# Hidden block of the last expert step transposed one projection earlier, and value columns computed token-major

**Trace summary.** The page is one execution under the profiler, slowest core; times in us unless marked ns, Lnnn a source line. Parts: engine busy times, 40 slices in busy tenths (PEclk is TensorE's granted clock), DMA queues, the critical chain, the costliest instruction groups (busy, mean ns, idle before and its releaser), DMA issues.

```text
span 1859.7 us, 29640 instructions
## 1 busy us (share of the span) xinstructions
PE 1825.2 (98%) x10921; PEld 1588.7 (85%) x10925; DVE 1464.5 (79%) x1697; ACT 1177.4 (63%) x1448; POOL 45.2 (2%) x15
## 2 busy tenths in 40 slices
PE   8999999999999999999999999999999999999995
PEld 7999998999989999996888888888888888888884
DVE  5685577544567665768999989999999999999998
ACT  6554444444447444445777787787787877777874
POOL 0000000000000000000101001000010010100100
PEclk9999999999999999999999999999999999999998
DMA  9444445555537333455999999999999999999994
GB/s 384 182 159 137 163 178 182 183 192 190 180 136 269 140 139 137 160 201 192 370 375 350 380 350 375 371 342 385 372 352 379 346 377 375 335 387 368 361 368 172
DMA packets 71870, 511.07 MB, mean 275 GB/s; under 512 B 8064, under 2 KB 8192, under 8 KB 10880
## 3 DMA queue, kind: packets, MB, share of 16 engines
q1 hardware_dynamic: 68944, 498.10, 70.9%
q10 hardware_dynamic: 1280, 6.32, 0.9%
q0 software_dynamic: 1584, 5.77, 0.9%
HBM read 508.06 MB, written 2.10 MB: 274 GB/s over the span
## 4 chain that ended last, share of the span: by engine, by line
PE 95%; DVE 3%; DMA 1%; ACT 1%; issue 0%; SPq 0%; DVEq 0%
PE PS L375 19%; PE PS L377 18%; PE PS L376 18%; PE PS L361 11%; PE PS L362 10%; PE PS L363 10%; PE PS L805 1%; DMA raw<-wstream 1%; PE PS L531 1%; PE PS L563 1%; PE PS L546 1%; DVE X L1260 0%; PE PS L846 0%; PE PS L847 0%; PE PS L541 0%; DVE bst L1230 0%
## 5 line engine op out<-in xcount | busy, mean ns | idle before, releaser
L1205 DVE TENSOR_TENSOR w_lo<-raw,w_hi 128x1024 fp32r<-128x1024 f32 x471 | 575.7, 1222 | 229.9 <-ACT w_hi L892 229.0
L892 ACT ACTIVATE w_hi<-raw 128x1024 fp32r<-128x1024 f32 x471 | 499.1, 1060 | 282.2 <-PE PS L377 210.1
L1208 DVE TENSOR_TENSOR w_lo<-raw,w_hi 128x1024 fp32r<-128x1024 f32 x471 | 574.0, 1219 | 0.0
L893 ACT ACTIVATE w_hi<-raw 128x1024 fp32r<-128x1024 f32 x471 | 493.1, 1047 | 0.0
L361 PE MATMUL PS<-xT_hi,w_hi 128*128 128x256 f32 x1408 | 404.2, 287 | 0.2 <-DVE w_lo L1208 0.2
L362 PE MATMUL PS<-xT_lo,w_hi 128*128 128x256 f32 x1408 | 398.2, 283 | 0.0
L363 PE MATMUL PS<-xT_hi,w_lo 128*128 128x256 f32 x1408 | 398.2, 283 | 0.0
L375 PE MATMUL PS<-w_hi,xT_hi 128*128 128x512 f32 x896 | 355.0, 396 | 1.5 <-DVE xT_lo L1677 1.5
L377 PE MATMUL PS<-w_hi,xT_lo 128*128 128x512 f32 x896 | 349.5, 390 | 0.0
L376 PE MATMUL PS<-w_lo,xT_hi 128*128 128x512 f32 x896 | 348.9, 389 | 0.0
L361 PEld LDWEIGHTS PS<-xT_hi,w_hi 128*128 128x128 f32 x1408 | 269.6, 192 | 10.3 <-issue 8.2
(11 more groups left out here) (266 smaller groups left out, 1429.8 us busy)
## 6 DMA issues: line engine op xcount, KB each, us to landing
raw<-wstream SPq DMA_DIRECT2D x472, 1024.0 KB, 6.7
soft<-ln ACTq DMA_DIRECT2D x4, 1024.0 KB, 5.6
X<-x SPq DMA_DIRECT2D x1, 1024.0 KB, 4.9
x_rows<-X ACTq DMA_DIRECT2D x1, 1024.0 KB, 5.0
out<-X ACTq DMA_DIRECT2D x2, 512.0 KB, 3.7
cst<-consts SPq DMA_DIRECT2D x1, 910.0 KB, 10.5
sm<-small SPq DMA_DIRECT2D x1, 729.0 KB, 12.3
rg<-constb SPq DMA_DIRECT2D x1, 337.0 KB, 10.9
```

Of the source, the lines that this page charges most:

```text
L892: activate(w_hi[:, at % RING, 0:SUB // 2], src[:, 0:SUB // 2], ACT.Copy).then_inc(half_done, 1)
L893: activate(w_hi[:, at % RING, SUB // 2:SUB], src[:, SUB // 2:SUB], ACT.Copy).then_inc(hi_done, 1)
L1205: v.tensor_tensor(w_lo[:, at % RING, 0:SUB // 2], src[:, 0:SUB // 2], w_hi[:, at % RING, 0:SUB // 2], ALU.subtract)
L1208: v.tensor_tensor(w_lo[:, at % RING, SUB // 2:SUB], src[:, SUB // 2:SUB], w_hi[:, at % RING, SUB // 2:SUB], ALU.subtract).then_inc(lo_done, 1)
```

**Starting point.**

| | before |
|---|---|
| median of 3 runs | 1862.42 us (1861.42 to 1862.79) |
| profiled execution | 1861.52 us, span 1859.7 us |
| TensorE matmul busy | 1825.2 us, 98% of the span, 10921 instructions |
| VectorE busy | 1464.5 us, 79% |
| ScalarE busy | 1177.4 us, 63% |
| chain that ended last | TensorE 95%, VectorE 3%, DMA 1%, ScalarE 1% |
| granted TensorE clock, mean | 0.996 |
| mixer and dense stage, 50 to 400 us | TensorE 349.67, VectorE 224.30, ScalarE 161.57 us busy, 170 GB/s |
| expert stage, 1100 to 1200 us | TensorE 99.38, VectorE 91.87, ScalarE 79.44 us busy, 367 GB/s |

**Task.**

```python
def token_mixer(x, w_in, ...):
    hcat = x @ w_in
    (q, kv, ngate, cb, cc, ch, rq, rk, rv, rg, mgate) = jnp.split(hcat, split_points(), axis=-1)
    kv = kv.reshape(b, t, 3, 2, NSA_KV_GROUPS, HEAD_DIM)   # [compressed, selected, window] x [key, value]
    ...
    y_a = nsa_attention(q, k_cmp, v_cmp, kv[:, :, 1, 0], kv[:, :, 1, 1], kv[:, :, 2, 0], kv[:, :, 2, 1], nsa_g)
    y_b = short_conv(cb, cc, ch, conv_w)
    o_r = retention(rq, rk, rv.reshape(b, t, RET_HEADS, RET_HEAD_DIM))
    ...
    return jnp.sum(gates * proj, axis=2) @ w_out

def moe_swiglu(x, w_router, w_gate, w_up, w_down):
    logits = (x @ w_router).astype(jnp.float32)
    top_v, top_i = lax.top_k(logits, TOP_K)
    ...
    for e in range(N_EXPERTS):
        out = out + combine[..., e:e + 1] * swiglu(x, w_gate[e], w_up[e], w_down[e])
    return out
```

**Change tried.** In the expert stage the hidden values of an item's last block are transposed between the two halves of the down projection before (`ahead`), and their high and low parts go to a place of their own (`hL_hi`, `hL_lo`, in the unused half of `xT`). For this the last pass of each engine's loop over the blocks is written out. ScalarE and VectorE make these parts ahead of the last split of that block. VectorE adds the first two scattered outputs after the split of piece 5 of an item instead of before it. In the mixer the three value units are computed with tokens on the partitions (`tm_unit`), with the columns of the keys and values of the attention regrouped on the host; the transposes of the values and the copies behind them are dropped.

```diff
@@ -76,6 +76,7 @@
+TOKEN_UNITS = (4, 16, 17)
...
@@ -361,6 +363,19 @@
+                return last
+
+            def tm_unit(bank, slot, middle=None):
+
+                for t in range(TT):
+                    if t and middle:
+                        middle()
+                    o, tok = PS[:, bank, t * T:(t + 1) * T], slice(t * P, (t + 1) * P)
+                    for k in range(DK):
+                        at = slice(k * 2 * P, (k + 1) * 2 * P)
+                        mm(o, xT_hi[:, k, tok], w_hi[:, slot, at], start=(k == 0), stop=False)
+                        mm(o, xT_hi[:, k, tok], w_lo[:, slot, at], start=False, stop=False)
+                        last = mm(o, xT_lo[:, k, tok], w_hi[:, slot, at], start=False, stop=(k == DK - 1))
                 return last
 
...
@@ -445,6 +460,9 @@
+                    if u in TOKEN_UNITS:
+                        tm_unit(PA[u % 2], (base + s) % RING, lambda: attention_between(s)).then_inc(sub_used, 1)
+                        return
                     fm_unit(PA[u % 2], (base + s) % RING, (0,) if u == 5 else (0, 1), xT_hi, xT_lo, DK, 2 * P,
...
@@ -463,13 +481,8 @@
-                def values_to_tokens():
+                def gates_to_tokens():
                     pe.wait_ge(act_free, unit_count(NU - 1, "act") * l + unit_count(5, "act"))
-                    pe.wait_ge(dve_free, unit_count(NU - 1, "dve") * l + unit_count(4, "dve"))
-                    for a in range(2):
-                        for t in range(TT):
-                            nc.tensor.transpose(PS[:, TB + 1, (2 * a + t) * P:(2 * a + t + 1) * P],
-                                                vT[:, a, t * P:(t + 1) * P], ident)
                     for t in range(TT):
                         last = nc.tensor.transpose(PS[:, TB, t * 24:(t + 1) * 24], ngT[:, t * P:(t + 1) * P],
                                                    ident[0:24, 0:24])
...
@@ -570,15 +583,6 @@
-                def ret_values(t):
-                    if t == 0:
-                        pe.wait_ge(act_free, unit_count(NU - 1, "act") * l + unit_count(U_RV + 1, "act"))
-                    else:
-                        pe.wait_ge(rv_rdy, TT * l + t)
-                    for h in range(RH):
-                        last = nc.tensor.transpose(PS[:, MB, h * P:(h + 1) * P], rvT[:, h, t * P:(t + 1) * P], ident)
-                    last.then_inc(rvt_ps, 1)
...
@@ -591,7 +595,7 @@
                     if h == 0:
-                        pe.wait_ge(rv_rdy, TT * l + TT)
+                        pe.wait_ge(act_free, unit_count(NU - 1, "act") * l + unit_count(U_RV + 1, "act"))
...
@@ -654,8 +658,6 @@
-                    if s in (23, 25):
-                        ret_values((s - 23) // 2)
                     if s == RET0:
...
@@ -792,6 +794,9 @@
+                def lhs_last(k, t):
+                    return hL_hi[:, k, :], hL_lo[:, k, :]
+
                 def up_half(s, at, bank, n):
...
@@ -805,11 +810,13 @@
-                def down(n, s, at, first, final):
+                def down(n, s, at, first, final, lhs=lhs_h, ahead=False):
                     pe.wait_ge(ehT_rdy, n + 1)
                     for h in range(2):
+                        if h and ahead:
+                            hidden_transposes(n + 1)
                         sub_ready(s + h)
-                        tm_block([(SB + c, 0, 512 * c) for c in range(2)], (at + h) % RING, lhs_h,
+                        tm_block([(SB + c, 0, 512 * c) for c in range(2)], (at + h) % RING, lhs,
                                  (2 * h, 2 * h + 1), 1024, first and h == 0, final and h == 1).then_inc(sub_used, 1)
...
@@ -833,7 +840,7 @@
-                    down(n, s + 4, at + 4, item is not None, False)
+                    down(n, s + 4, at + 4, item is not None, False, ahead=last)
 
...
@@ -856,12 +863,11 @@
-                    with pe.Fori(1, NB - 1) as b:
+                    with pe.Fori(1, NB - 2) as b:
                         body(i * NB + b, s0 + b * 6 + 4, MOE0 + 4)
-                    n = i * NB + (NB - 1)
-                    hidden_transposes(n)
+                    body(i * NB + (NB - 2), s0 + (FFN - 8), MOE0 + 4, last=True)
                     gathered(i + 1)
-                    down(n, s0 + (FFN - 2), MOE0 + 4, False, True)
+                    down(i * NB + (NB - 1), s0 + (FFN - 2), MOE0 + 4, False, True, lhs_last)
                 pe.wait_ge(xe_rdy, n_items * 2 + 2)
...
@@ -951,9 +957,9 @@
-                                activate(kT[half * DH:(half + 1) * DH, 0, g, :], pa(3)[g * DH:(g + 1) * DH, 0, :],
-                                         ACT.Copy)
-                        activate(vT[:, 0, :], pa(3)[:, 1, :], ACT.Copy).then_inc(act_free, 1)
+                                last = activate(kT[half * DH:(half + 1) * DH, :, g, :], pa(3)[g * DH:(g + 1) * DH],
+                                                ACT.Copy)
+                        last.then_inc(act_free, 1)
                     elif s == 9:
...
@@ -965,9 +971,8 @@
-                        c = 2 * (s - 20)
-                        act.wait_ge(yB_lo, l + 1)
-                        activate(rvT[:, c:c + 2], pa(s), ACT.Copy).then_inc(act_free, 1)
+                        c = (s - 20) * T
+                        activate(rv[:, :, c:c + T], pa(s), ACT.Copy).then_inc(act_free, 1)
...
@@ -1048,13 +1053,7 @@
-                                 bias=0.5, scale=0.5)
-                        activate(V[:, :, :, :].rearrange("p a t c -> p (a t c)"), PS[:, TB + 1, :],
-                                 ACT.Copy).then_inc(v_rdy, 1)
-                    if s in (22, 24):
-                        t = (s - 22) // 2
-                        act.wait_ge(rvt_ps, TT * l + t + 1)
-                        activate(rv[:, t, :], PS[:, MB, :], ACT.Copy).then_inc(rv_rdy, 1)
+                                 bias=0.5, scale=0.5).then_inc(v_rdy, 1)
...
@@ -1115,8 +1114,14 @@
-                def body(n, k, s, item=None):
+                def hidden_last(n):
+                    act.wait_ge(et_ps, n + 1)
+                    activate(hL_hi, PS[:, YB, :].rearrange("p (k t) -> p k t", k=4), ACT.Copy).then_inc(ehT_hi, 1)
+
+                def body(n, k, s, item=None, last=False):
                     for c in range(6):
+                        if c == 5 and last:
+                            hidden_last(n + 1)
...
@@ -1140,10 +1145,11 @@
-                    with act.Fori(1, NB - 1) as b:
+                    with act.Fori(1, NB - 2) as b:
                         body(i * NB + b, i * NB + b, s0 + b * 6 + 4)
+                    k = i * NB + (NB - 2)
+                    body(k, k, s0 + (FFN - 8), last=True)
                     k = i * NB + (NB - 1)
-                    hidden_block(k)
                     split(MOE0 + 6, k)
                     gather(i + 1)
...
@@ -1356,10 +1362,8 @@
                     elif s == 7:
-                        for g in range(NG):
-                            for half in range(2):
-                                v.tensor_copy(kT[half * DH:(half + 1) * DH, 1, g, :], pa(4)[g * DH:(g + 1) * DH, 0, :])
-                        v.tensor_copy(vT[:, 1, :], pa(4)[:, 1, :]).then_inc(dve_free, 1)
+                        v.tensor_copy(V[:, :, :, :].rearrange("p a t c -> p t a c"),
+                                      pa(4).rearrange("p t (a c) -> p t a c", a=2)).then_inc(dve_free, 1)
...
@@ -1690,8 +1694,15 @@
-                def body(n, k, s, item=None):
+                def lower_last(n):
+                    dve.wait_ge(ehT_hi, n + 1)
+                    v.tensor_tensor(hL_lo, PS[:, YB, :].rearrange("p (k t) -> p k t", k=4), hL_hi,
+                                    ALU.subtract).then_inc(ehT_rdy, 1)
+
+                def body(n, k, s, item=None, last=False):
                     for c in range(6):
+                        if c == 5 and last:
+                            lower_last(n + 1)
                         if c == 1 and item is not None:
                             add_scattered(item, (2, 3))
...
@@ -1732,14 +1743,15 @@
                     split(MOE0 + 4, i * NB)
+                    split(MOE0 + 5, i * NB)
                     add_scattered(i, (0, 1))
-                    split(MOE0 + 5, i * NB)
                     hidden_block(i * NB, s0 + 3)
                     body(i * NB, i * NB, s0 + 4, i)
-                    with dve.Fori(1, NB - 1) as b:
+                    with dve.Fori(1, NB - 2) as b:
                         body(i * NB + b, i * NB + b, s0 + b * 6 + 4)
+                    k = i * NB + (NB - 2)
+                    body(k, k, s0 + (FFN - 8), last=True)
                     k = i * NB + (NB - 1)
-                    lower(k)
                     split(MOE0 + 6, k)
                     gather(i + 1)
...
@@ -1782,6 +1794,8 @@
         q, kv, ng, rest = w[:, :512], w[:, 512:1280], w[:, 1280:1304], w[:, 1304:]
+        kv = kv.reshape(D, 3, 2, NG * DH)
+        kv = np.concatenate([kv[:, 0].reshape(D, -1), kv[:, 1:, 0].reshape(D, -1), kv[:, 1:, 1].reshape(D, -1)], 1)
```

(13 more changed lines are left out.)

**Outcome.** About level: a run takes 0.46% less time than it did.

| | before | after |
|---|---|---|
| median, timed together (5 runs each) | 1862.42 us (1860.72 to 1864.11) | 1853.60 us (1852.51 to 1854.63) |
| span of the profiled execution | 1859.7 us | 1851.8 us |
| TensorE matmul busy, instructions | 1825.2 us, 10921 | 1821.3 us, 10901 |
| VectorE busy | 1464.5 us | 1460.3 us |
| first scatter matmul of the expert stage | 869.04 us | 866.55 us |

The ratio after to before is 0.9954, 95% interval 0.9940 to 0.9967: faster by 8.8 us.

What follows compares the result with a forecast made beforehand. TensorE, busy 98% of the span, was taken to bound the kernel, with VectorE close behind in the expert stage. From 1862.4 us, 6.0 (expert) and 2.1 (mixer) were subtracted, giving 1854.3 us, range 1850.5 to 1858.3.

Steps and rivals of the forecast that it cites:

- the end of each expert item: Expert stage, item's end: moving the hidden transposes and their split ahead saves 0.75 us an item, 6.0 us in all.
- the transposes that stay: Expert item's end: hidden and gathered transposes estimated at 1.35 us in place of 2.09; eight gathered alone 0.9 to 1.0.
- the second term: Mixer, two layers: six groups of four transposes go, each holding TensorE for 0.35 us, so 2.1 us.
- units computed with tokens on the partitions: Mixer value units: as many matmuls of the same size as before, so nothing gained or lost there.
- The new order of the sums: Expert stage, VectorE: one split arrives sooner, VectorE's total unchanged; at most 0.1 us an item, counted as nil.
- The danger that was named: Expert block's last split: copy and subtraction ahead delay weights 1.3 us an item; about 1870 us; slower by over 0.2%: 0.03.

**Why the prediction came out as it did.**

The change made the kernel faster by 8.8 us, 1862.42 to 1853.60 us. The forecast was 1854.3 us, 8.1 us less than before.

**The main cause is the end of each expert item.** There TensorE transposed the last hidden block, transposed the gathered tokens, and then waited for ScalarE and VectorE to split the hidden block. With the transposes placed in the down projection ahead, the split is done 2.0 us before it is wanted and the wait is gone: 5.0 us in 8 waits before, none after. An item shrank from 122.05 to 121.19 us, and with this part alone the last matmul of the expert stage came 6.7 us sooner and the kernel took 1854.9 us. The mechanism was forecast; the term was mis-sized. It said 0.75 us an item and 6.0 us in all; it was 0.86 us an item after the first, 0.66 us in the first, and 6.6 us in all. The forecast took 1.35 us for the transposes that stay; they cost 0.36 + 0.79 = 1.15 us, the eight gathered ones 0.79 us and not 0.9 to 1.0. A part is paid back: there are now two groups and behind each the first weight matmul takes 0.31 us to the next instead of 0.23 us, one such place more than before, so that 2.09 - 1.15 - 0.08 = 0.86 us is left.

**The mixer was the second term, and too small as well.** The forecast counted six groups of four transposes at 0.35 us, 2.1 us. Measured were 2.5 us, six steps of 0.41 to 0.43 us. What was missed is that the first weight matmul behind a group takes 0.20 us to the next instead of 0.12 us. That units computed with tokens on the partitions cost the same as the others held: one matmul of 256 columns each 0.12 us in both forms. With this part alone the kernel took 1859.41 us.

**The new order of the sums was counted as nil, and is nearly that.** With the sums put back ahead of the split the kernel took 1852.8 us, against 1853.6 us, too close for the times to tell apart. In the items after the first TensorE gains 0.11 to 0.16 us at the piece whose split comes sooner and has lost it again when the second piece behind it begins, because VectorE does the same work in both orders and sets the pace for these pieces: both take 121.19 us. The first item is 0.18 us longer with the new order (120.79 against 120.61 us), so on TensorE the order costs about 0.2 us.

**The danger that was named did not come.** The copy and the subtraction ahead of the block's last split could have delayed weights by 1.3 us an item. The split ended at 976.95 us and its piece was wanted at about 979.1 us, so there were some 2 us to spare. VectorE is busy 92 of 100 us in this stage, but that is an average: it is late in the pieces after an item's start (one low part ends at 1003.71 us and TensorE takes it up at 1003.76 us) and 2 us ahead at its end, where the change acts.

**The forecast did not look at the end of the kernel, and there it was lucky.** Its two terms were 0.6 and 0.4 us too small: TensorE was 9.1 us sooner at its last matmul, not 8.1 us. The medians fell by 8.8 us and the profiled span by 7.9 us. Behind the last matmul the end is shared by the store of the output and three spare indirect gathers for items that these data do not need. They stretch the store from 2.6 us to as much as 5.7 us and in some executions end last themselves. They cost both kernels about the same: without them the kernel before took 1859.24 us and the kernel after 1850.12 us, 3.4 and 3.5 us less and 9.12 us apart. So they do not take away a part of the gain that these runs could show; they blur it. With runs 1.5 to 3.4 us apart the interval of the gain goes from 6.1 to 11.2 us. The forecast came within 0.7 us of the measured time and its terms within 1.0 us of TensorE's 9.1 us; that the first distance is the smaller one lies in this blur.

TensorE's busy time would have told less than half of the gain: it fell by 3.9 us, from 1825.2 to 1821.3 us, while its last matmul moved by 9.1 us. The other 5.2 us were idle time ahead of the last matmul, the wait of 5.0 us above all. Its busy share stood at 98% in both kernels. The Trainium skill, page "Perfetto Trace Analysis", section "Identifying the Most-Contended Engine", says that the matmul busy share is no good measure of how close a kernel is to the roofline, since matmuls are pipelined; that fits these traces, where the share did not move while the last matmul came 9.1 us sooner.

**What to carry to other kernels.**

Price what is taken out of a pipelined engine from starts, not durations, up to the second instruction behind the gap: four transposes recorded at 0.27 us each cost 0.35 us up to the next matmul and 0.43 us in all. Where the last step of a loop needs a result that the engine beside it makes, move its request one stage ahead into a place of its own; look then at the latest moment at which each delayed piece of work is wanted, and not at the average load of the engine that does it. When a gain is to be read to a microsecond, follow it to the last matmul, the last write and the last store one after the other: work left over for cases that do not occur can stand in the last of these.

**What the runs showed of the hardware that was not expected.**

Three leftover indirect gathers of 128 rows held back an output store from another queue. The two stores of 512 KB landed in 2.6 us each without them in both kernels, and in up to 5.7 us beside them. They cost 3.4 and 3.5 us of the medians and nearly all of the spread: in runs made together the kernel before ranged from 1861.32 to 1863.64 us, without the gathers from 1859.21 to 1859.48 us.

The share of VectorE in the chain that ended last is not a measure of what it costs. With the sums behind the split it was 6%, with the sums ahead of it 2%, at spans of 1851.8 and 1851.6 us: where two engines run level, a shift of 0.1 us moves the chain from one to the other.

In six of the seven kernels profiled TensorE's clock fell once in the opening to its lower level, 1.2 GHz, for about 3 us, each time soon after TensorE had stood waiting for 2.4 to 2.6 us; in the kernel before it did not, although there it had stood for 2.59 and 2.21 us. What the fall costs depends on what comes next. From 11.6 to 14.9 us in the kernel after it cost nothing that could be seen behind it, as the next wait for data shrank from 2.21 to 1.33 us. From 26.5 to 29.8 us, behind that wait, it put one execution of the kernel with the mixer part alone back by 1.0 us; that execution took 1860.93 us, the longest of eleven, with a median of 1859.41 us. Between the kernels before and after the clock is no part of the gain: their weight matmuls start within 0.1 us of each other behind the opening.
